# x loaded in column quarters between the first weight chunks, small parameters issued by GpSimd

**Profiler page.** One profiled execution on the slowest core, in us unless ns is written; L12 is line 12 of the kernel. 1 busy time (PEld: TensorE's weight loads), 2 busy tenths in 40 slices (PEclk: granted clock), 3 DMA queues, 4 the chain that ended last, 5 costly groups with the idle time before them and its releaser, 6 DMA issues.

```text
span 1776.3 us, 21774 instructions
## 1 busy us (share of the span) xinstructions
PE 1678.1 (94%) x7925; PEld 1381.0 (78%) x7925; DVE 1083.2 (61%) x1534; ACT 776.2 (44%) x1017; POOL 5.9 (0%) x25
## 2 busy tenths in 40 slices
PE   6999898998899899898999899999999999999998
PEld 5878677787675797787887788888878888888787
DVE  3699996667752576787565564444445444444443
ACT  3433465534431355434465464444433444444332
POOL 0000000000000000000000000000000000000000
PEclk8999999998999899999999999999999999999999
DMA  8554442554457253333654355555555555555553
GB/s 300 202 178 127 149 146 77 187 196 149 143 166 239 74 170 118 119 95 143 237 176 156 119 166 191 189 189 189 189 188 190 190 192 190 189 189 189 186 190 118
DMA packets 159479, 301.42 MB, mean 170 GB/s; under 512 B 5430, under 2 KB 24699, under 8 KB 158634
## 3 DMA queue, kind: packets, MB, share of 16 engines
q1 hardware_dynamic: 159402, 300.39, 50.8%
HBM read 298.27 MB, written 2.10 MB: 169 GB/s over the span
## 4 chain that ended last, share of the span: by engine, by line
PE 81%; DVE 12%; issue 3%; ACT 2%; DMA 1%; SPq 0%; DVEq 0%; ACTq 0%
PE ps_g L344 24%; PE ps_g L346 24%; PE ps_g L345 24%; DVE cT L1726 3%; DVE lo L363 3%; PE ps_m L276 2%; PE ps_m L932 1%; ACT hi L355 1%; DMA raw<-in_w_in_dram 1%; PE ps_m L1046 0%; PE ps_m L988 0%; PE ps_m L835 0%; PE ps_m L915 0%; DVE x L1898 0%; PE ps_m L996 0%
## 5 line engine op out<-in xcount | busy, mean ns | idle before, releaser
L363 DVE TENSOR_TENSOR lo<-raw,hi 128x1024 fp32r<-128x1024 f32 (+3 forms) x552 | 655.3, 1190 | 560.3 <-ACT hi L355 553.3
L355 ACT CAST hi<-raw 128x1024 fp32r<-128x1024 f32 (+3 forms) x552 | 563.8, 1024 | 809.2 <-PE ps_g L346 755.5
L344 PE MATMUL ps_g<-hi,aH 128*128 128x512 f32 (+3 forms) x1696 | 666.7, 393 | 26.0 <-DVE lo L363 20.3
L345 PE MATMUL ps_g<-lo,aH 128*128 128x512 f32 (+3 forms) x1696 | 652.9, 385 | 0.0
L346 PE MATMUL ps_g<-hi,aL 128*128 128x512 f32 (+3 forms) x1696 | 652.7, 385 | 0.0
L344 PEld LDWEIGHTS ps_g<-hi,aH 128*128 128x128 f32 x1696 | 325.5, 192 | 90.1 <-issue 30.2
L346 PEld LDWEIGHTS ps_g<-hi,aL 128*128 128x128 f32 x1696 | 324.9, 192 | 63.1
L345 PEld LDWEIGHTS ps_g<-lo,aH 128*128 128x128 f32 x1696 | 325.6, 192 | 59.2 <-issue 0.5
L344 PE MATMUL ps_g<-hi,guH 128*128 128x512 f32 x352 | 137.1, 390 | 0.0
L346 PE MATMUL ps_g<-hi,guL 128*128 128x512 f32 x352 | 137.0, 389 | 0.0
L345 PE MATMUL ps_g<-lo,guH 128*128 128x512 f32 x352 | 136.9, 389 | 0.0
(11 more groups left out here) (342 smaller groups left out, 1135.2 us busy)
## 6 DMA issues: line engine op xcount, KB each, us to landing
raw<-in_w_gu_dram SPq DMA_DIRECT2D x88, 1024.0 KB, 5.0
raw<-in_w_in_dram SPq DMA_DIRECT2D x76, 1024.0 KB, 5.2
raw<-in_w_down_dram SPq DMA_DIRECT2D x44, 1024.0 KB, 5.1
raw<-in_w_out_dram SPq DMA_DIRECT2D x32, 1024.0 KB, 5.1
raw<-in_w_ck_dram SPq DMA_DIRECT2D x8, 1024.0 KB, 5.3
raw<-in_w_cv_dram SPq DMA_DIRECT2D x8, 1024.0 KB, 5.5
raw<-in_w_in_dram SPq DMA_DIRECT2D x12, 512.0 KB, 3.7
raw<-in_w_cq_dram SPq DMA_DIRECT2D x4, 1024.0 KB, 5.5
```

Source lines behind the costliest of these rows:

```text
L344: pe.matmul(dst, xh, wh, start=first, stop=False)
L345: pe.matmul(dst, xh, wl, start=False, stop=False)
L355: act.copy(step_view(hi, s), raw_view(s)).then_inc(s_hi, 1)
L363: dve.tensor_tensor(step_view(lo, s), raw_view(s), step_view(hi, s).bitcast(F32), ALU.subtract).then_inc(s_lo, 1)
```

**Starting point.**

| | before |
|---|---|
| median of 3 runs | 1780.81 us (1778.14 to 1782.61) |
| profiled execution, its own time | 1778.34 us |
| its span | 1776.3 us |
| PE busy | 1678.1 us (94%) |
| DVE busy | 1083.2 us (61%) |
| ACT busy | 776.2 us (44%) |
| DMA, mean over the span | 170 GB/s, 301.42 MB |
| chain that ended last | PE 81%, DVE 12%, issue 3%, ACT 2%, DMA 1% |

**Reference program.**

```python
proj = jnp.einsum("bsd,de->bse", x, w_in) + b_in          # 256 x 2048 times 2048 x 5376
c_val, c_glu, c_gate, q, k, v, a_gate = jnp.split(proj, SPLIT_POINTS, axis=-1)
y_conv = conformer_conv_branch(c_val, c_glu, conv_w, conv_b, conv_ln_g, conv_ln_b) * silu(c_gate)
y_attn = swa_sink_attention(q, k, v, sinks) * silu(a_gate)
y = jnp.concatenate([y_conv, y_attn], -1) @ w_out + b_out
x = layer_norm(ALPHA * x + y, ln_g, ln_b)
# then a second layer: sparse attention, gated linear attention, cross attention, feed-forward
```

**Change tried.** x is loaded in four quarters by columns (both token tiles, 512 columns, 1 MB/2 each), each ahead of one of the first four weight chunks, with a semaphore per quarter. PE transposes units 0 and 1 before the first step and one unit after each of the first six steps. ACT and DVE take units and steps in turn. The 23 small parameter loads are issued by GpSimd, ahead of its later constants; the two broadcast rows of the layer norm are issued by SP with the group `q1` and have a semaphore of their own. The bias row of `cv0` is issued ahead of chunk 3 instead of chunk 0.

```diff
-        s_x = sem("x_landed")
+        s_x = [sem(f"x_columns_landed{i}") for i in range(4)]
+        s_lnr = sem("layer_norm_rows_landed")
...
         @block.sync
         def _(sp):
-            sp.dma_start(x[:, 0, :], a["x"][0, 0:P, :]).then_inc(s_x, 16)
-            sp.dma_start(x[:, 1, :], a["x"][0, P:T, :]).then_inc(s_x, 16)
-            params = [(param_rows[r0:r0 + n, :], a[name][0].rearrange("(r c) -> r c", c=P))
-                      for name, r0, n in row_loads]
-            params += [...]
...
+                if c < 4:
+                    sp.dma_start(x[:, :, c * NG:(c + 1) * NG],
+                                 a["x"][0].rearrange("(t p) d -> p t d", p=P)[:, :, c * NG:(c + 1) * NG]
+                                 ).then_inc(s_x[c], 16)
-                if g is not None and g["name"] in bias_groups and c == g["c0"]:
+                if g is not None and g["name"] in bias_groups and c == (g["c0"] if g["i"] else 3):
...
                 load(c)
-                if c < 5:
-                    for dst, src in params[6 * c:6 * c + 6]:
-                        sp.dma_start(dst, src).then_inc(s_par, 16)
+                if g is not None and g["name"] == "q1" and c == g["c0"]:
+                    for i, name in enumerate(("ln_g", "ln_b")):
+                        sp.dma_start(ln_rows[:, i, :], a[name][0].partition_broadcast(P)).then_inc(s_lnr, 16)
...
         @block.gpsimd
...
+            for name, r0, n in row_loads:
+                pool.dma_start(param_rows[r0:r0 + n, :], a[name][0].rearrange("(r c) -> r c", c=P)
+                               ).then_inc(s_par, 16)
+            pool.dma_start(pe_rows[0:32, :], a["pe_k_2"][0]).then_inc(s_par, 16)
+            pool.dma_start(pe_rows[32:64, :], a["pe_v_2"][0]).then_inc(s_par, 16)
+            pool.dma_start(pe_rows[64:80, :], a["ln_g"][0].rearrange("(r c) -> r c", c=P)).then_inc(s_par, 16)
+            pool.dma_start(pe_rows[80:96, :], a["ln_b"][0].rearrange("(r c) -> r c", c=P)).then_inc(s_par, 16)
+            pool.dma_start(cw_rows[:, :], a["conv_w"][0]).then_inc(s_par, 16)
+            pool.dma_start(sinks[:], a["sinks"][0].partition_broadcast(P)).then_inc(s_par, 16)
+            pool.dma_start(bgate[:], a["b_nsa_gate_2"][0].partition_broadcast(P)).then_inc(s_par, 16)
             pool.memset(hT[:, :, 0:TAPS - 1], 0.0).then_inc(s_pad, 1)
...
         @block.tensor
...
-            pe.wait_ge(s_x, 32)
-            build_pe(pe, "x", lambda k, t: x[:, t, k * P:(k + 1) * P], only=range(0, 4))
+
+            def x_T(us):
+                build_pe(pe, "x", lambda k, t: x[:, t, k * P:(k + 1) * P],
+                         lambda u: pe.wait_ge(s_x[u // 2], 16), only=us)
+            x_T([0, 1])
...
-                    if g["i"] == 0 and j < 4:
-                        build_pe(pe, "x", lambda k, t: x[:, t, k * P:(k + 1) * P], only=[j + 4])
+                    if g["i"] == 0 and j < 6:
+                        x_T([j + 2])
...
         @block.scalar
-            for s in range(LEAD):
+            for s in range(2):
+                build_act(act, "x", A(aH), only=[s])
                 split_hi(act, s)
-            build_act(act, "x", A(aH), only=range(0, 4))
...
                 for j in range(g["ns"]):
+                    if g["i"] == 0 and j < 6:
+                        build_act(act, "x", A(aH), only=[j + 2])
+                    if g["i"] == 0 and j == 0:
+                        split_hi(act, 2)
                     split_hi(act, g["s0"] + j + LEAD)
-                    if g["i"] == 0 and j < 4:
-                        build_act(act, "x", A(aH), only=[j + 4])
...
         @block.vector
-            for u in range(3):
+            for u in range(8):
                 build_dve(dve, "x", A(aH), A(aL), only=[u])
-                keep_up(u - LEAD)
-            build_dve(dve, "x", A(aH), A(aL), only=[3])
-            for u in range(4, 8):
-                keep_up(u - 4)
-                build_dve(dve, "x", A(aH), A(aL), only=[u])
+                keep_up(u - LEAD if u < 2 else u - 2)
...
             def layer_norm_gain(q):
+                dve.wait_ge(s_lnr, 32)
```

More of the change, by code:

```diff
@@ L410, in stack_kernel @@
                      ("g_cq_2", GCQ, 1), ("g_ck_2", GCK, 1), ("g_nsa_out_2", GNS, 1), ("g_gla_out_2", GGL, 2)]
-        N_PAR = 16 * (len(row_loads) + 4 + 1 + 1 + 1 + 2)
+        N_PAR = 16 * (len(row_loads) + 4 + 1 + 1 + 1)
         s_cols = sem("param_columns_in_psum")
```

**Estimate beforehand.** The prediction took PE's wait for data at the start to shift everything behind it: first product 9.4 us earlier, less 0.9 us of extra transposes, net -8.5, so 1780.8 - 8.5 = 1772.3 us, range 1767.5 to 1778.5.

**After the run.** The edit hardly moved the run time (-0.48%).

| | before | changed |
|---|---|---|
| median of 5 runs | 1780.77 us (1778.14 to 1782.61) | 1772.33 us (1771.35 to 1772.61) |
| profiled execution, its own time | 1778.34 us | 1772.45 us |
| its span | 1776.3 us | 1770.2 us |
| first product starts | 20.25 us | 11.06 us |
| transposes of the small parameters start (first weight load) | 46.13 us | 37.73 us |

The ratio is 0.9952, with a 95% interval of 0.9942 to 0.9963: the change takes 8.4 us off. As times that is a gain of 6.6 to 10.3 us. The difference of the two profiled executions is smaller, 5.9 us: the one recorded of the kernel before, at 1778.34 us, is a low one (its five timed runs go from 1778.14 to 1782.61).

What follows compares the result with a forecast made beforehand.

Steps and rivals of the forecast that it cites:

- The start: Before PE's first product: chunk 0 lands at 8.3 us, one hi copy and one lo follow, first product at 10.8, 9.4 us earlier.
- The 1.6 us that the prediction added: At chunk 0's landing: 1.5 MB is there at 6.7 us by data rate, but the landing was put at 8.3.
- The extra transposes: PE's first steps: two more units transposed between steps instead of in idle time, costing 2 x 0.44 = 0.9 us.
- The later chunks: Chunks after the first with their quarters of x: 1.5 MB or 3.8 us each, faster than PE's two steps.
- The parameters: Small parameter loads must be landed when PE transposes them, near 38 us; at about 1 us each they are in time.
- The prediction's way to a slower kernel: GpSimd's issue: 23 loads at 2.46 us each land near 61 us, PE stands 23 us, 1795 us; slower given 0.07.
- the clock column: PE's first products: their low clock (0.50, the 1.2 GHz level) stays, since PE still idles before them.
- All of it at the end: Kernel's end: DVE, which sets the convolution's pace, starts earlier by the same amount, so all 8.5 us is kept.
- the forecast's 8.5: Whole kernel: net gain of 8.5 us, from 1780.8 to 1772.3 us; faster by over 0.3% given 0.79.

**Why the prediction was right, and where a step of it was not.**

**Main cause.** The kernel gained 8.4 us (1780.77 to 1772.33) because its first product starts at 11.06 us instead of 20.25, 9.2 us earlier, and PE hardly waits from there to the end of the first group. Two changes made that, and each alone gave a part of it. With the order of the engines changed alone, ACT and DVE take unit and step in turn, but the first chunk still lands behind the whole of x, at 13.3 us; the first product starts at 15.7 us and the kernel takes 1776.5 us, 4.4 us less. With the loads changed alone, the first chunk is there at 8.7 us, but ACT first splits step 2, whose chunk lands at 13.05 us; the first product starts at 16.8 us and the kernel takes 1778.8 us, 2.1 us less (interval 0.5 to 3.7). The first product comes 4.5 and 3.5 us earlier by either alone, 8.0 in sum, and 9.2 with both; the small parameters' transposes come 4.1 and 3.2 us earlier, and 8.4 with both.

**The start.** Predicted: the first chunk lands at 8.3 us, one hi copy and one lo follow, first product at 10.8. Measured: 8.61, 1.04 and 1.23 us, 11.06. Bytes over the data rate alone would have given 6.7 us. The 1.6 us that the prediction added, because the old first chunk had also come later than its bytes, were nearly right: the landing is seen 1.9 us after what the bytes ask at 412 GB/s. The profile shows where two parts of it come from. Data flowed at 290 GB/s in the mean from 2 to 7.3 us, so even with nothing else in between, the bytes of the first quarter and the first chunk would have been there only at about 7.3 us. And when the chunk was seen, at 8.6 us, 2.06 MB had been moved in all, 0.5 MB of them for other loads. The page "DMA: Bandwidth & Descriptors" of the Trainium skill, section "Anatomy of one DMA — SWDGE (gpsimd) path", puts a fixed cost of about 2 us on a DMA that GpSimd issues, most of it for the confirmation that the last byte has landed. The first chunk is issued by SP, and no run here takes such a cost apart from the sharing of the DMA engines with the next loads.

**The extra transposes.** Predicted: two more units between the steps cost 0.9 us. Measured: 9.19 us at the first product became 8.40 us at the transposes of the parameters, a cost of 0.8 us.

**The later chunks.** Predicted: 1.5 MB in 3.8 us comes faster than PE uses it. PE took 6.4 us for two steps with their transposes, and no wait for data shows behind the first product in the first 50 us.

**The parameters.** The prediction's way to a slower kernel was that GpSimd might take 2.46 us for each of 23 loads. It took 0.48 to 0.69 us for each; the last was issued at 12.99 us and landed 5.3 us later, at about 18.3, and PE needed them at 37.7. With these loads back on SP alone the kernel took 1772.97 us (ratio 0.9955, interval 0.9941 to 0.9969; the change itself 0.9952), with the first product at 10.96 us. Who issues them makes no difference that was measured. The page "DMA: Bandwidth & Descriptors" of the Trainium skill, section "Issuing engines are not separate DMA queues", says that DMAs from different engines share the same hardware and that spreading the issue saves only issuing time; these two times agree.

**The step that missed: the clock column.** The prediction said that the low clock of the first products, which the column of the kernel before gave as "0.50, the 1.2 GHz level", would stay. The granted clock of the changed kernel reads 1.00, the 2.4 GHz level, all through its first step (stretch, busy us of PE, PEld, DVE, ACT, POOL, granted clock, DMA share, GB/s):

```profile
11.00:13.00 2.00, 1.94 (x5) 1.59 (x6) 1.65 (x2) 0.08 (x1) 2.00 (x5) 1.00 1.08 383
13.00:15.00 2.00, 2.00 (x6) 1.55 (x5) 0.00 (x0) 0.00 (x0) 1.79 (x5) 1.00 1.06 372
15.00:16.00 1.00, 1.00 (x4) 0.77 (x3) 0.00 (x0) 0.00 (x0) 0.71 (x3) 1.00 1.08 385
16.00:18.00 2.00, 2.00 (x12) 1.71 (x11) 0.69 (x1) 1.34 (x2) 0.09 (x1) 1.00 1.03 292
```

and yet the products of that step follow one another at 0.43 us, as they did at 0.50 in the kernel before, and at 0.23 us from about 15.8 us on. First two products of the kernel before, then those of the changed one:

```profile
21.24 0.63 PE L346 MATMUL ps_g<-hi,aL 128*128 128x512 f32 x1
21.67 0.63 PE L344 MATMUL ps_g<-hi,aH 128*128 128x512 f32 x1
```

```profile
13.33 0.63 PE L347 MATMUL ps_g<-hi,aL 128*128 128x512 f32 x1
13.75 0.63 PE L345 MATMUL ps_g<-hi,aH 128*128 128x512 f32 x1
14.18 0.63 PE L346 MATMUL ps_g<-lo,aH 128*128 128x512 f32 x1
...
16.93 0.40 PE L347 MATMUL ps_g<-hi,aL 128*128 128x512 f32 x1
17.16 0.40 PE L345 MATMUL ps_g<-hi,aH 128*128 128x512 f32 x1
```

So the reading failed, but the term in the sum, no gain and no loss, held, because the pace was the same. Near the start of a profile the column says less than the spacing of equal products: in the kernel before it also read 1.00 while the first 16 transposes took 3.52 us (from 8.35 us), 0.22 us each, and 0.50 only from about 15 us on. With ten products of the identity put ahead of them, the first eight transposes of the changed kernel took 1.09 us, 0.14 us each. The page "TensorE: Matmul & The Clock Gate" of the Trainium skill, section "Seeing it yourself", warns that the clock's trace events have been seen to be unreliable; the rows above agree. Its section "Wait — 56ns, not 53.3ns?" gives 426.7 ns between products of 512 columns at 1.2 GHz, and the rows here have 0.43 us. With ten more such products behind the transposes, the first five real products came about 0.23 us apart, and then the pace fell to 0.43 with the column at 0.50. So the slow start does come from what PE did before.

**All of it at the end.** Predicted: the start's gain is kept. In the medians it is (8.4 us at the parameters, 8.4 us at the end), but so close an agreement, as that with the forecast's 8.5, is partly luck, as the interval goes from 6.6 to 10.3 us. In the two profiled executions the gain isn't quite kept: the convolution's last multiply-add starts at 270.9 us before and 264.1 after, 6.8 us earlier, and the spans differ by 6.1 us. Its first and last operations in the kernel before and then in the changed one (durations in ns, min/median/max, then first and last start):

```profile
L1726 DVE SCALAR_TENSOR_TENSOR cT<-hT,convw,cT x240: 475/506/590, 86.1 to 270.9; 128x256 f32<-128x256 f32 x120
L1722 DVE TENSOR_SCALAR cT<-hT,convw,cols x8: 409/448/489, 83.4 to 169.0; 128x256 f32<-128x256 f32 x8
```

```profile
L1730 DVE SCALAR_TENSOR_TENSOR cT<-hT,convw,cT x240: 474/484/530, 77.7 to 264.1; 128x256 f32<-128x256 f32 x120
L1726 DVE TENSOR_SCALAR cT<-hT,convw,cols x8: 408/425/446, 75.0 to 160.7; 128x256 f32<-128x256 f32 x8
```

The stage begins 8.4 us earlier and ends 6.8 us earlier. The two halves of the change show the same against the same recorded execution: with the order of the engines alone 4.1 us at the parameters became 2.3 us of the span, with the loads alone 3.2 us became a span 0.5 us longer. That execution of the kernel before took 1778.34 us, 2.4 us under its median, so at least a part of the shortfall is likely its own; the spread between executions was 4.5 us for the kernel before and 1.3 us for the changed one.

The medians may hold a part that is not the change's. The mean granted clock of a whole execution differs between executions. Of 21 further runs of the kernel before, nine read 0.978 or 0.979 and took 1781.24 to 1784.01 us, and six read 0.983 or 0.984 and took 1779.45 to 1780.64 us. All five of the changed kernel read 0.983 or 0.984. Taken at 0.983 and 0.984 alone, the medians differ by 7.6 us for the change, 3.6 us for the order alone and 2.5 us for the loads alone (three runs), each 0.5 to 0.8 us less than what the small parameters' transposes gained. The clock does not order all runs (four of the kernel before at 0.981 took 1778.05 to 1780.89 us), and whether the later start brings the low readings or chance does stays open.

**What to carry to other kernels.**

When a kernel's start waits for data, ask of each engine which load its next instruction in program order needs, and not only when the first needed byte arrives: here the loads alone gave 2.1 us, the order of the engines alone 4.4 us, and both together 8.4 us. Where the main engine then hardly waits, a gain at the start can come out at the end nearly one to one: here 9.2 us at the first product, less 0.8 us for work that the old idle time had hidden, became 8.4 us in the medians. Moving the 23 small loads away from between the large ones gained nothing that was measured (1772.97 us with them on SP, 1772.33 us without).

**What the runs showed of the hardware that was not expected.**

The granted clock read 1.00 while PE's products kept the pace of the 1.2 GHz level (0.43 us instead of 0.23) for the first 4.5 us of products. With added products from 1.6 us on, PE's fast pace was reached and held through eight transposes; after 1.95 us of idling it lasted about one microsecond of real products and was lost for 3 us. In the changed kernel, transposes alone (5.94 to 7.88 us) left the first products slow, but no run here parts them from the idle time behind them.

GpSimd issued each small load in 0.48 to 0.69 us, and it landed 4.9 to 5.7 us after its issue for all 23 of them, from 0.5 KB to 124 KB, while the core's transfers together ran at 168 GB/s (2 to 3 us) rising to 365 to 408 GB/s (5 to 16 us).
